# Clearing a scatter table in the feed-forward stage instead of the mixer

### Which function is being tuned?

```python
for l in range(DEPTH):                      # first block
    h = h + 0.5 * _swiglu(_rmsnorm(h, ffn1_norm[l]), ...)
    h = h + _hybrid_mixer(_rmsnorm(h, mix_norm[l]), ...)
    h = h + 0.5 * _swiglu(_rmsnorm(h, ffn2_norm[l]), ...)
h = _rmsnorm(h, final_norm)
...
for l in range(DEPTH):                      # second block
    mix = _mixer(h, w_in[l], ...)
    h = _layer_norm(ALPHA * h + mix, ...)
    ffn = _peer(h, peer_wq[l], peer_k1[l], peer_k2[l], peer_u[l], peer_v[l])
    h = _layer_norm(ALPHA * h + ffn, ...)
```

### Which lines change?

The 16 clearing transfers of a layer leave the middle of the mixer's program of GpSimd and stand behind the two norm requests that open the second feed-forward stage. Their number, size and what waits for them are the same.

```diff
@@ pool_mix1
             pool.dma_start(ew[:, :, 0:T], row_dram[l].partition_broadcast(P)).then_inc(bm_in, 16)
             serve(pool, qn)
 
-            to_clear = second_dram[l].rearrange("(r k p t) o -> r p k (t o)", r=ZEROED, p=P, t=T)
-            for r in range(ZEROED):
-                pool.dma_start(to_clear[r][:, :, 0:P], back0[:, 0:P].unsqueeze(1).broadcast_to([P, NKEYS // ZEROED, P]))\
-                    .then_inc(zeroed, 16)
-
             pool.wait_ge(ev("conv_silu"), 3 * l + 3)
@@ the program of GpSimd
                 pool_mix1(pool, step, f"mix1{l}", l)
                 serve(pool, st[:, 2:3])
                 serve(pool, st[:, 3:4])
+                to_clear = second_dram[l].rearrange("(r k p t) o -> r p k (t o)", r=ZEROED, p=P, t=T)
+                for r in range(ZEROED):
+                    pool.dma_start(to_clear[r][:, :, 0:P], back0[:, 0:P].unsqueeze(1).broadcast_to([P, NKEYS // ZEROED, P]))\
+                        .then_inc(zeroed, 16)
```

### What does the profiler show before the change?

The page is one execution under the profiler, slowest core; times in us unless marked ns, Lnnn a source line. Parts: engine busy times, 40 slices in busy tenths (PEclk is TensorE's granted clock), DMA queues, the critical chain, the costliest instruction groups (busy, mean ns, idle before and its releaser), DMA issues.

```text
span 2986.9 us, 54746 instructions
## 1 busy us (share of the span) xinstructions
PE 2928.5 (98%) x18452; PEld 2598.6 (87%) x18452; DVE 2124.6 (71%) x3656; ACT 1498.2 (50%) x2410; POOL 680.0 (23%) x443
## 2 busy tenths in 40 slices
PE   8999999999999999999999999999999999999998
PEld 7888888888878888899999988888899999988887
DVE  6667566766766667758986677777758996767776
ACT  4455444444554445445555544455545555554544
POOL 0002100000021002117877400000207877500000
PEclk9998999999999999999999999999999999999999
DMA  6545455555473554457887677776446888777775
GB/s 222 190 161 180 153 167 186 174 183 189 148 233 113 184 187 152 157 173 199 198 211 189 176 247 262 243 240 203 163 163 191 196 209 197 176 235 266 239 244 189
DMA packets 255982, 581.52 MB, mean 195 GB/s; under 512 B 61336, under 2 KB 127168, under 8 KB 255344
## 3 DMA queue, kind: packets, MB, share of 16 engines
q1 hardware_dynamic: 210656, 547.94, 56.8%
q0 software_dynamic: 45200, 31.93, 6.9%
HBM read 542.92 MB, written 36.84 MB: 194 GB/s over the span
## 4 chain that ended last, share of the span: by engine, by line
PE 81%; DVE 10%; ACT 4%; issue 2%; DMA 2%; POOL 1%; SPq 0%; DVEq 0%; ACTq 0%
PE acc L785 31%; PE work L721 26%; PE work L731 9%; PE work L733 5%; DVE wsp L457 4%; PE acc L1205 2%; PE acc L849 2%; ACT wsp L454 2%; DMA ring<-in_stream 2%; PE acc L1342 1%; ACT scratch L1421 1%; PE work L1127 0%; POOL st L584 0%; DVE scratch L2033 0%; PE work L1242 0%
## 5 line engine op out<-in xcount | busy, mean ns | idle before, releaser
L457 DVE TENSOR_TENSOR wsp<-ring,wsp 128x1024 fp32r<-128x1024 f32 x908 | 1105.2, 1225 | 568.7 <-ACT wsp L454 564.4
L454 ACT ACTIVATE wsp<-ring 128x1024 fp32r<-128x1024 f32 x944 | 984.9, 1052 | 506.1 <-PE work L721 251.8
L721 PE MATMUL work<-xsp,wsp 128*128 128x256 f32 x7872 | 971.7, 285 | 6.2 <-DVE wsp L457 3.2
L721 PEld LDWEIGHTS work<-xsp,wsp 128*128 128x128 f32 x7872 | 953.8, 192 | 11.2 <-DVE wsp L457 4.5
L785 PE MATMUL acc<-wsp,hsp 128*128 128x512 f32 x4128 | 955.4, 390 | 6.6 <-DVE hsp L2676 4.7
L785 PEld LDWEIGHTS acc<-wsp,hsp 128*128 128x128 f32 x4128 | 767.8, 188 | 171.1 <-issue 4.4
L731 PE MATMUL work<-xsp,wsp 128*128 128x512 f32 x1408 | 503.7, 400 | 6.5 <-DVE xsp L1861 5.0
L688 POOL DMA_INDIRECT second_dram<-rows_sb,spots x256 | 465.8, 1819 | 148.4 <-issue 90.8
L733 PE MATMUL work<-xsp,wsp 128*128 128x256 f32 x1408 | 395.8, 281 | 0.0
L731 PEld LDWEIGHTS work<-xsp,wsp 128*128 128x128 f32 x1408 | 265.4, 188 | 74.6 <-DVE xsp L1861 6.1
L584 POOL TENSOR_TENSOR st<-st,mhalf 128x1 f32<-128x1 f32 x24 | 20.6, 862 | 1356.4 <-DVE st L1881 805.0
(11 more groups left out here) (355 smaller groups left out, 2138.1 us busy)
## 6 DMA issues: line engine op xcount, KB each, us to landing
ring<-in_stream SPq DMA_DIRECT2D x944, 512.0 KB
back<-second_dram SPq DMA_DIRECT2D x256, 128.0 KB, 3.2
second_dram<-back POOLq DMA_DIRECT2D x32, 512.0 KB, 13.3
second_dram<-arena SPq DMA_DIRECT2D x184, 64.0 KB
rows_sb<-in_rows POOLq DMA_DIRECT2D x10, 512.0 KB, 6.4
second_dram<-acts SPq DMA_DIRECT2D x72, 64.0 KB
second_dram<-rows_sb,spots POOLq DMA_INDIRECT x256
h_saved_dram<-h POOLq DMA_DIRECT2D x2, 1024.0 KB, 5.0
```

What stands on the lines that cost most here:

```text
L454: self.eng.activation(dst[:, 0, :], src, ACT.Copy).then_inc(high_done, 1)
L457: self.eng.tensor_tensor(dst[:, 1, :], src, dst[:, 0, :].bitcast(F32), ALU.subtract)\
L721: mm = pe.matmul(out_, lhsT=w[:, a, 128 * c:128 * c + 128], rhs=xsp[:, b, c, :], start=(c == 0 and n == 0), stop=(c == DC - 1 and n == 2))
```

### How fast was the old version?

| | |
|---|---|
| median of three runs | 2987.77 us |
| profiled execution, its own time | 2988.89 us |
| its span | 2986.9 us |
| TensorE matmul busy | 2928.5 us (98%) |
| VectorE busy | 2124.6 us (71%) |
| ScalarE busy | 1498.2 us (50%) |
| GpSimd busy | 680.0 us (23%) |
| queue of SyncE, bytes and share of 16 DMA engines | 547.94 MB, 56.8% |
| queue of GpSimd, bytes and share of 16 DMA engines | 31.93 MB, 6.9% |

### What was predicted before the run?

The prediction took TensorE to set the end where the change acts. Plus 13 us in the feed-forward stages and minus 4.5 in the mixers made about 8 us more, or 2995 us, between 2982 and 3012.

### Did it help?

Change in run time: +0.42%.

The kernel became slower: 3001.95 us (median of six runs, 2995.16 to 3003.57) against 2987.98 us (six runs, 2987.52 to 2992.1), by the means a ratio of 1.0042 with a 95% interval of 1.0029 to 1.0055 (the two medians differ by 14.0 us or 0.47%). The profiled execution took 3000.61 us, its span 2998.6 us, 11.7 us more than before. Where these lie is read from the chain of work that ended last: a stage is counted from the last residual addition of the stage ahead of it to its own.

What follows compares the result with a forecast made beforehand.

Steps and rivals of the forecast that it cites:

- the clears would starve the weight stream of the feed-forward stage: Second feed-forward stage: clears saturate the DMA engines some 40 us, a load taking 9.89 us; slower given 0.48.
- What that would cost: Feed-forward stages receiving the clears: 4 to 9 us lost per layer, 8 to 18 in both.
- The first step: Feed-forward stage under the clears: weights at 106 GB/s against 187, a 40% deficit over 40 us, 16 us.
- The second step: Feed-forward stage: slots of ring and split buffer, about five units or 8 to 12 us, absorb over half the deficit.
- What the mixers would give back: Mixers of both layers, freed of clears: 3 to 6 us gained in both, with some idling and half-clock counted.
- The sum: Whole kernel: plus 13 for the feed-forward stages, minus 4.5 for the mixers, about 8 us slower, 2995 us.
- The way to the other side: Feed-forward stage: three loads in flight get half the engines, about 189 GB/s, nothing lost; 2983 us; faster given 0.17.
- GpSimd's stall at the sixteenth clear delays nobody: Second feed-forward stage: GpSimd's stall there costs no time, as its next duty comes a stage later.

### Why was the prediction right in direction and low in size?

**Main cause.** The clears were issued as a burst, up to 15 transfers of 512 KB in flight, beside a weight stream that has at most three loads in flight (one for each buffer of its ring) and that TensorE cannot do without. While the burst lasted, the weights got about a third of the DMA engines' time (31.5%, the clears 69.5%), a load took 8 to 9.6 us, a ring buffer turned in 12.1 us, and TensorE idled 6.5 us within 30 us in layer 0. Layer 0's stage went from 192.2 to 200.2 us and layer 1's from 192.9 to 203.1 us. With the same transfers in the same place, but one in flight at a time, the stages took 192.7 and 194.6 us and the kernel 2987.25 us in place of 3001.95. That run shows that it is the burst, not the bytes and not the number of issues. With two in flight the kernel took 2990.37 us, with four 3000.67 us. Between these two the mean wait from a load's issue to its first packet rises from 1.7 to 3.8 us (4.2 us in the burst), while the time in which its packets move hardly changes (3.2 and 3.5 us, 3.1 in the burst). What holds a load back ahead of its first packet is not shown, nor whether it is the number of clears in flight or that from four on they leave the engines no break (with two, no packet of a clear was in service for 15% of the time, with four there was no such time).

**That the clears would starve the weight stream of the feed-forward stage: right.** The prediction took a load of 9.89 us under the clears from the mixer and carried it over to the stage in which weights are needed fastest. The loads on the path there took 9.61, 8.98 and 8.06 us in layer 0. It gave "slower" a chance of 0.48, so its direction was hardly more than an even bet.

**What that would cost, 8 to 18 us in both layers with 13 in the sum: 18.2 us.** This is one of the two terms that were mis-sized, and that it came this near is in part luck, because two of its steps missed in opposite directions. The first step was the deficit: weights at 106 GB/s against 187, or 16 us in 40 us. Measured, they moved 5.21 MB in 40 us (130 GB/s), and the same 40 us of the stage before had moved 6.39 MB (160 GB/s) and not 187 GB/s. What was missing is 1.18 MB, or 6.3 us at 187 GB/s. The second step let the units waiting in the ring and in the split buffers absorb 8 to 12 us (five units at 2.8 us would be 14 us). Layer 0 lost 8.0 us, so the buffers absorbed nothing that these rows show. With the burst started in mid-stage instead (3005.21 us) the weights moved 5.69 MB in 40 us, where the kernel before moves 7.50 MB. That is 9.7 us missing, and that stage lost 9.9 us: again nothing was absorbed, so it isn't the opening of the stage that made the buffers thin. How full they were when the burst came was not read. The prediction's own steps, 16 less 8 to 12, give 4 to 8 us a layer and not its 4 to 9.

**What the mixers would give back, 3 to 6 us with 4.5 in the sum: 6.9 us in the profiled runs, 5.9 in layer 0 and 1.0 in layer 1.** This is the other mis-sized term; the prediction counted it without a row that gives its size. Removing the clears shortened TensorE's longest wait for VectorE there from 3.1 to 1.7 us in layer 0 and from 2.8 to 1.7 us in layer 1. Most of the rest of layer 0's gain is the granted clock, 0.95 on average in that mixer before and 0.98 after: TensorE's busy time there fell by 4.6 us at the same work. In layer 1 the clock went the other way, 0.98 to 0.97. In the six kernels without clears in the mixers (the change and its five variants) layer 0's mixer took 181.8 to 184.9 us, against 187.6 before, and layer 1's 183.2 to 185.3, against 184.5. Two of the six took 184.9 us in layer 0, at a clock of 0.96, so only 2.8 of the 5.9 us are common to all six, and the gain in layer 1 is within what varies between runs. Whether the low-clock spells of layer 0 before the change were due to the clears was not tried.

**The sum, plus 8 us or 2995: measured 14 us or 3001.95 by the medians.** The loss was 5 us larger than the sum had it and the gain 2 us larger; the profiled pair differs by 11.7 us, of which 0.4 us lie in stages the change doesn't touch. The other 2 us of the 14 are the distance of the two profiled runs from their medians.

**The way to the other side, half of the engines' time for the weights and no loss, 2983 us: wrong for this burst. With two clears in flight the half came true, but not the gain.** There the weights got 51.7% and the clears 46.7% with 1276 and 1277 packets, the stages took 193.4 and 195.9 us, 1.2 and 3.0 us more than before the change, and the kernel took 2990.37 us. On the page "DMA: Bandwidth & Descriptors", section "Queues, rings and completion order", the Trainium skill says that each DMA engine goes round the queues that have work, packet by packet. By that rule the packets with two in flight agree; with four (1681 of the clears to 1017) and with the burst (1836 to 1044) the trace does not show an even turn over the stretch. Part of this is that the weights at times had nothing in service although loads were outstanding: in the burst fewer than two of their packets were in service for 27% of 390 to 420 us (from 405.7 to 406.9 us one weight packet to 117 of the clears, with a load outstanding since 403.49 us), and in the remaining time they were 41% of the packets in service, nearer to an even turn.

**That GpSimd's stall at the sixteenth clear delays nobody: right.** It stood 26.7 us in the stage after the change, and its next duty came 157 us after that. The issuing itself cost nothing either: TensorE was fully busy while GpSimd issued, and VectorE's low part of a unit took 1222 ns under the burst and 1221 ns with one clear in flight.

### What carries over to other kernels?

In this kernel a mean DMA share of 0.57 left room for more bytes, but not for a burst: what a second queue costs a stream is read from the time of one load and the turns of its buffers, not from the share that is free. Here bulk transfers that nobody waits for could go beside a stream that sets the end if few were in flight at a time (one or two, 2987 to 2990 us) or if they were paced by the stream's own count (2986.5 us); four at once already cost about what fifteen did. None of these was faster than the kernel before by more than 0.1%, so the move itself brought nothing even where it cost nothing. Moving such a burst from a stage of small dependent steps to one that is bound by TensorE and fed by a ring of three buffers moved it to where late units were paid for: the buffers absorbed nothing that the rows show. A deeper ring was not tried.

### What did the runs show of the hardware that was not expected?

- The share of the weight stream steps down between two and four transfers in flight on the other queue: 51.7% of the engines with two, 32.9% with four, 31.5% with up to 15. What steps up there is the wait ahead of a load's first packet (1.7, 3.8 and 4.2 us), not the time that its packets move (3.2, 3.5 and 3.1 us).
- GpSimd could issue 15 of the transfers at 0.9 us each, and the sixteenth waited: 26.7 us after the change, 24.4 us before it in the mixer of layer 0. The profile names only "issue" for it:

```profile
POOL second_dram L631 <- issue: 26.7, 1, 26.7
```

- In the mixer of layer 0 before the change, TensorE was busy 1.92 of 5 us at a mean granted clock of 0.83, and the clock was 0.50, the lower of its two levels (1.2 GHz), in the next 5 us; both lines are of the stretches of the kernel before:

```profile
290.00:295.00 5.00, 1.92 (x17) 1.75 (x16) 2.76 (x4) 4.24 (x9) 2.74 (x4) 0.83 1.01 356
295.00:300.00 5.00, 5.00 (x18) 4.29 (x17) 2.45 (x6) 2.69 (x10) 0.00 (x0) 0.50 1.00 282
```

In the starved stage of layer 0 after the change TensorE was busy 7.45 to 8.05 of 10 us and kept a clock of 1.00; in that of layer 1 one stretch of 5 us showed 0.66.
